# A gate tile two items earlier, the keys' third gate ahead of the fourth convolution, and a branch tile between the probability transposes of the last heads

**Profile.** The page is one execution under the profiler, slowest core; times in us unless marked ns, Lnnn a source line. Parts: engine busy times, 40 slices in busy tenths (PEclk is TensorE's granted clock), DMA queues, the critical chain, the costliest instruction groups (busy, mean ns, idle before and its releaser), DMA issues.

```text
span 292.9 us, 8629 instructions; the slowest of 8 cores (285.3 to 292.9 us)
## 1 busy us (share of the span) xinstructions
PE 270.7 (92%) x3553; PEld 223.4 (76%) x3553; DVE 133.8 (46%) x328; ACT 91.2 (31%) x200; POOL 4.4 (1%) x16
## 2 busy tenths in 40 slices
PE   5999999999995999999999798996999999999981
PEld 4776887888884788897877488985987777777940
DVE  0656664688877216845743401210254323333442
ACT  3486216441013456264234220000421111111141
POOL 1030100000000000000000000000000000000000
PEclk9999799999997799999989858897598888888998
DMA  6999954694899040489299999999999999991001
GB/s 186 215 307 348 338 178 159 216 269 147 265 279 314 9 143 0 147 271 295 65 302 286 304 343 347 331 351 338 330 336 340 340 329 285 349 332 77 2 2 36
DMA packets 11387, 69.66 MB, mean 238 GB/s; under 512 B 1295, under 2 KB 1551, under 8 KB 3413
## 3 DMA queue, kind: packets, MB, share of 16 engines
q1 hardware_dynamic: 11125, 68.83, 73.8%
q10 hardware_dynamic: 224, 0.28, 0.3%
HBM read 68.84 MB, written 0.26 MB: 236 GB/s over the span
## 4 chain that ended last, share of the span: by engine, by line
PE 70%; DVE 12%; issue 7%; ACT 7%; DMA 1%; DVEq 0%; ACTq 0%
PE ps L250 69%; DVE cacc L1013 2%; DMA par<-params 1%; ACT w_hi L632 1%; PE ps L254 1%; ACT dec L754 1%; DVE cacc L1011 1%; DVE ps L1008 1%; DVE qcv L1082 1%; ACT ps L703 1%; DVE cv L1191 1%; DVE w_lo L834 0%; DVE kmT L1022 0%; DVE rows L935 0%; DVE rows L947 0%
## 5 line engine op out<-in xcount | busy, mean ns | idle before, releaser
L250 PEld LDWEIGHTS ps<-h,w_slot 128*64 128x64 f32 (+1 forms) x1302 | 57.5, 161 | 7.2 <-issue 5.9
L250 PE MATMUL ps<-h,w_slot 128*64 128x66 f32 (+1 forms) x1302 | 59.2, 247 | 0.0
L250 PEld LDWEIGHTS ps<-h_own,w_slot 128*64 128x64 f32 x896 | 27.0, 138 | 2.6 <-issue 2.6
L250 PE MATMUL ps<-w_hi,hT_hi 128*128 128x512 f32 x64 | 26.5, 448 | 2.0 <-ACT w_hi L643 2.0
L250 PE MATMUL ps<-hT_hi,w_hi 128*128 128x512 f32 x64 | 28.1, 438 | 0.0
L250 PE MATMUL ps<-h_own,w_slot 128*64 128x66 f32 (+1 forms) x896 | 28.0, 223 | 0.0
L250 PE MATMUL ps<-hT_hi,w_lo 128*128 128x512 f32 x64 | 26.8, 419 | 0.0
L250 PE MATMUL ps<-hT_lo,w_hi 128*128 128x512 f32 x64 | 26.7, 417 | 0.0
L1191 DVE SCALAR_TENSOR_TENSOR cv<-ps,par,cv 128x64 f32<-128x64 f32 x88 | 18.9, 277 | 14.1 <-ACT cv L796 12.9
L250 PE MATMUL ps<-w_hi,hT_lo 128*128 128x512 f32 x64 | 25.2, 426 | 0.0
L250 PE MATMUL ps<-w_lo,hT_hi 128*128 128x512 f32 x64 | 25.2, 425 | 0.0
(11 more groups left out here) (216 smaller groups left out, 311.7 us busy)
## 6 DMA issues: line engine op xcount, KB each, us to landing
w_slot<-w SPq DMA_DIRECT2D x62, 1024.0 KB, 15.4
x_win<-xT SPq DMA_DIRECT2D x8, 256.0 KB, 7.8
w_slot<-w SPq DMA_DIRECT2D x4, 256.0 KB, 6.5
gF<-g_final SPq DMA_DIRECT2D x2, 128.0 KB, 15.6
par<-params ACTq DMA_DIRECT2D x1, 145.5 KB, 3.9
mask_f<-key_mask SPq DMA_DIRECT2D x1, 132.0 KB
wif<-w_if SPq DMA_DIRECT2D x1, 128.0 KB, 9.1
out<-out_sb SPq DMA_DIRECT2D x1, 128.0 KB, 2.4
```

Of the source, the lines that this page charges most:

```text
L250: return self.eng.matmul(out, lhsT, rhs, start=start, stop=stop)
```

**Starting point.**

| what | value |
| --- | --- |
| time, median of 2 runs | 293.09 us (292.46 to 293.73) |
| the profiled execution: its time, span of its slowest core | 294.56 us, 292.9 us |
| TensorE busy | 270.7 us, 92% of the span |
| VectorE, ScalarE busy | 133.8 us, 91.2 us |
| TensorE share of the chain that ended last | 70% |
| weight loads, all | 68.83 MB in one queue, 73.8% of its engines' span |
| three loads issued one behind the other | first at 53.75 us, last at 57.64 us; DMA busy share 1.01 from 56 to 64 us, at 317 and 279 GB/s |
| 86 to 90 us | TensorE busy 3.92 us, clock 0.81 |
| 90 to 94 us | TensorE busy 0.82 us, clock 0.79 |
| 100 to 106 us | TensorE busy 6.00 us, clock 1.00 |
| 160 to 166 us | TensorE busy 6.00 us, clock 0.92 |
| 166 to 171 us | TensorE busy 2.19 us, clock 0.59 |
| 171 to 180 us | TensorE busy 8.17 us, clock 0.81 |

**Computes.**

```python
h = rms_norm(x, norm_mix_g)
q_a,k_a,v_a,q_m,k_m,v_m,o_m,i_m,f_m,g_a,g_m = split(h @ w_in)
y_attn  = merge_heads(moba_attention(rope(q_a), rope(k_a), v_a)) @ w_branch_attn
qm, km  = split(silu(causal_dwconv([q_m, k_m], conv_mlstm)))      # width 4
hm      = rms_norm(mlstm_chunkwise(qm, km, v_m, i_m + i_bias, f_m + f_bias))
y_mlstm = (hm * sigmoid(o_m)) @ w_branch_mlstm
x = x + (sigmoid(g_a) * y_attn + sigmoid(g_m) * y_mlstm) @ w_out
x = x + (silu(gate) * up) @ w_down      # gate, up = split(causal_dwconv(rms_norm(x) @ w_up))
return rms_norm(x, norm_final_g)
```

**Patch.** The gate tile GM 1 (two halves of the depth) is computed after item 15, not after item 16. On VectorE the gate of the keys' third part (n = 2) is computed in item 15 ahead of the fourth convolution, not behind it, and the gate of the fourth part ahead of what else item 16 does; the code of the gate is the same, in a function. The branch tile BM 0 is computed after item 31, behind the transposes of heads 4 and 5 and ahead of those of heads 6 and 7, not after item 30. LOADS is derived from ORDER, and so the two tiles of GM 1 stand in it ahead of the first tile of KA, not behind it.

```diff
@@ between(i)
-          14: [("QM",)], 16: [("GM", 1, 0), ("GM", 1, 1)], 17: [("gcol",), ("decay",), ("expm",)], 18: [("cos",), ("sin",)],
+          14: [("QM",)], 15: [("GM", 1, 0), ("GM", 1, 1)], 17: [("gcol",), ("decay",), ("expm",)], 18: [("cos",), ("sin",)],
...
-          29: [("score", 4), ("score", 5), ("probT", 2), ("probT", 3)], 30: [("BM", 0)],
-          31: [("score", 6), ("score", 7), ("probT", 4), ("probT", 5)]}
+          29: [("score", 4), ("score", 5), ("probT", 2), ("probT", 3)], 31: [("score", 6), ("score", 7), ("probT", 4), ("probT", 5), ("BM", 0)]}
@@ VectorE
+            def gate_k(n):
+
+                dve.wait_ge(km_tanh, n + 1)
+                dve.scalar_tensor_tensor(kmT[:, n, :], B(("KM", n)), 1.0, cacc[:, n % 2, :], ALU.add, ALU.mult).then_inc(
+                    km_ready, 1)
+                dve.wait_ge(km_ready, n + 1)
+                dve.nop().then_inc(freesem(("KM", n)), 1)
...
+                    if 15 <= i < 17:
+                        gate_k(i - 13)
                     if m >= 0 and KV[u] == "KM":
                         tag, a = ("KM", m), cacc[:, m % 2, :]
...
-                    if 13 <= i < 17:
-
-                        n = i - 13
-                        dve.wait_ge(km_tanh, n + 1)
-                        dve.scalar_tensor_tensor(kmT[:, n, :], B(("KM", n)), 1.0, cacc[:, n % 2, :], ALU.add,
-                                                 ALU.mult).then_inc(km_ready, 1)
-                        dve.wait_ge(km_ready, n + 1)
-                        dve.nop().then_inc(freesem(("KM", n)), 1)
+                    if 13 <= i < 15:
+                        gate_k(i - 13)
```

**After the run.** The edit cost 1.5% of the run time.

| | before | after |
| --- | --- | --- |
| median of all runs | 294.11 us (10 runs) | 298.03 us (11 runs) |
| lowest | 292.46 us | 296.71 us |
| ratio | | 1.0153, 95% interval 1.0112 to 1.0194 |
| profiled execution: its time, span of the slowest core | 294.56 us, 292.9 us (core 3) | 297.07 us, 295.4 us (core 2) |

The change makes the kernel slower by 1.5%, about 4.5 us. In part of the executions, the profiled one of the kernel before among them, the clock of one die (cores 0 to 3 or 4 to 7) was lower than the other's; ratios here leave these out, and where too few others are left (two of the experiments) no ratio is given and the stretches of the trace are read instead.

A forecast was written before the change was run, and what follows sets the result against it. It took the VectorE and ScalarE chain to the decay exponentials as the next limit on TensorE around the key gates. Sum: 293.1 + 3.0 + 2.0 - 2.1 - 1.2 = 294.8 us, range 290.5 to 298.

The forecast's parts named there:

- the order of the loads: Weight queue: the rotary keys' first load comes third, not first, of three issued, so VectorE's split starts 2.1 us later.
- when the load lands: Rotary keys' first load: as third of a full queue, 3 MB at about 300 GB/s, it lands near 64.3 us.
- VectorE passes the lateness on in full: VectorE, from the split of the keys' weights to the fourth convolution: no slack, so the full 2.1 us is passed on.
- The third gate ahead of the fourth convolution: VectorE's chain to the decay exponentials: a gate of 0.69 us and a link lengthen it by 0.95 us.
- The removed wait: TensorE's 3.21 us ahead of the exp(-m) transpose goes, but the next limit, the sine transpose, follows 0.21 us behind.
- the clock took about 2 us: TensorE's slow clock (0.56) after the wait, which then cost little, now falls on items 19 and 20: about 2 us.
- The branch tile between the transposes: Last heads: BM 0 (2.09 us) fills a 2.10 us wait, saving 2.1 us, and perhaps 1.2 us of clock dip.

**Why the prediction's direction held and its size did not.**

The prediction was 294.8 us, 1.7 us more than before, with a range up to 298.0 us. The measured median was 298.03 us, just above that, at a ratio of 1.0153 (about 4.5 us more than before). The main cause of the outcome is one that it had named, the order of the loads, at less than half of what it cost. The weight loads follow the item list, so a gate tile moved two items forward took its two 1 MB loads past the rotary keys' first load. With the old load order put back in the changed kernel and nothing else, the ratio fell from 1.0153 to 1.0007; with the load order alone put into the kernel before, it was 1.0256.

- **The step that failed: when the load lands.** The prediction took 3 MB at about 300 GB/s from the first of three issues, which put the load at 64.3 us, 14.4 us after a matmul of the gate rows at 49.87 us that all kernels share, and the split on VectorE 2.1 us later than before. Measured, ScalarE got the load 16.9 us after that matmul (median of the cores, 14.9 to 17.6), and VectorE's split came 4.5 us later (18.91 instead of 14.40 us). From the first issue, 3.9 us after that matmul, 3.1 MB took 13.0 us, which is 242 GB/s. The trace of the kernel before already had this time: the load that stood third there was issued at 57.65 us and landed 8.9 us later, at 66.6 us, 16.7 us after the same matmul (15.6 to 17.9 us over the cores). The queue was not full but empty when the first of the three was issued at 53.75 us. No byte moved until 54.5 us, then 3.1 MB took until 66.0 us at 275 GB/s, and the landing came after that. On core 2 of the changed kernel, with the first issue at 56.21 us, nothing moved for 2.3 us, then the bytes went at 345 GB/s, and the landing at 69.3 us came 1.8 us behind them. Core 3 before (three stretches, the last two columns are DMA share and GB/s, and the third load's issue, whose last number is the us to its landing), then core 2 after:

```profile
53.00:54.50 1.50, 1.50 (x33) 1.09 (x34) 1.22 (x3) 0.81 (x2) 0.00 (x0) 1.00 0.00 0
54.50:66.00 11.50, 11.50 (x209) 10.08 (x206) 8.40 (x18) 6.01 (x6) 0.00 (x0) 0.94 0.94 275
66.00:66.50 0.50, 0.50 (x24) 0.50 (x22) 0.50 (x2) 0.00 (x0) 0.00 (x0) 1.00 0.00 0
w_slot<-w SPq DMA_DIRECT2D x1, 1024.0 KB, 8.9
...
56.20:58.50 2.30, 2.30 (x82) 2.30 (x83) 1.23 (x2) 2.13 (x3) 0.00 (x0) 1.00 0.00 0
58.50:67.50 9.00, 9.00 (x137) 7.62 (x134) 6.17 (x16) 0.88 (x2) 0.00 (x0) 1.00 0.92 345
```

- **That VectorE passes the lateness on in full was right.** On the core profiled before, VectorE was busy with the gate rows until 64.3 us. ScalarE began its split 9.57 us after the gate-rows matmul and took 1.9 us for it, and VectorE came to its own at 14.40 us, so that 2.8 us were hidden: of the load's 7.3 us of lateness 4.5 us were left. Beyond that nothing gives. From the split to the gate of the mLSTM queries it took 21.0 us in every kernel run.
- **The third gate ahead of the fourth convolution: 0.95 us forecast, 1.0 us measured.** With this alone changed the sine transpose came 15.42 instead of 14.43 us behind the gate of the queries.
- **The removed wait was worth nothing, as forecast, and the clock took about 2 us, as forecast.** TensorE no longer stood 3.21 us ahead of the exp(-m) transpose, but 4.90 us ahead of the cosine and 3.20 us ahead of the sine transpose: the first waits for VectorE's copy of the gate columns (gcol), the second for ScalarE's decay exponentials, at the end of the chain of both engines. The granted clock was 0.50 from 104 to 112 us, and the stretch from the sine transpose to the first mLSTM score, in which TensorE never stands, grew from 5.97 to 8.11 us. With the gate tile moved alone, loads in the old order, the sine transpose stood where it had, this stretch grew to 7.54 us, and the kernel slowed by 0.6% (0.1 to 1.1%): the gate tile's new place is a loss even without the load.
- **The branch tile between the transposes: 3.3 us forecast, 4.2 us measured, so undersized.** It filled the wait of 2.10 us, and the clock there was 1.00 (171 to 180 us, where the last heads now stand) instead of 0.59 (166 to 171 us before). With this tile moved alone, the stretch between the transposes of the two branches' outputs (hm, then attention) fell from 26.86 to 22.64 us, and 3.5 us (standard error 0.6 us) of that reached the end on cores 4 to 7.

The measured sum of these terms is 4.5 + 1.0 + 2.1 - 4.2 = 3.4 us of the 4.5 us. The rest is open. The spread of the cores does not supply it: the split came 14.4 us after the gate rows on all cores before and 16.9 to 19.6 us after them in the changed kernel, but the whole way from the gate rows to the attention transpose grew by 2.6 us both for the median core (127.45 to 130.09 us) and for the latest (128.50 to 131.08 us); that this is less than 3.4 us comes of adding up medians of parts. The two profiled executions differ by 2.5 us, 294.56 against 297.07 us. So the traces show where these 2.5 us lie, and not what the other executions took beyond them.

**What to carry to other kernels.**

Where the order of the loads is derived from the order of the work, a tile moved forward moves its loads too: list the queue before and after, and price each load that falls back by the landing that the trace of before shows for the load in its new place, and not by bytes over a rate. Here that landing, 66.6 us, stood in the trace, and the estimate by the rate said 64.3 us. A wait that is removed is worth only its distance to the next limit; here, on the core profiled, the next one lay 0.21 us behind it, and the idle time came back at a place where the slow clock behind it could no longer hide. Filling a wait with work that is ready, as the branch tile did here, can pay more than the wait: 2.1 us of wait and about as much of the clock's dip behind it.

**What the runs showed of the hardware.**

A load that is third in the queue takes far longer than one at its head. On the core profiled before, the keys' load was issued at 53.75 us and its split began at 59.15 us, 5.4 us later, with two more issued behind it; the third of them landed 8.9 us after its issue. As the last of the three the keys' load was issued at 60.1 us on the core profiled after and arrived at 69.3 us, 9.2 us later. Out of an empty queue the first byte moved 0.75 us after the issue in the one trace and 2.3 us after it in the other. The Trainium skill states in "DMA: Bandwidth & Descriptors", section "Queues, rings and completion order", that the descriptors of one issuing engine are consumed in ring order on each DMA engine; the two times agree with that.

TensorE's clock fell while it was busy, shortly after a wait of only 1.56 us with small products behind it. The granted clock was 1.00 from 90 to 95 us, through the wait, 0.69 from 95 to 96 us and 0.50 from 96 to 98 us. These rows of the changed kernel's core 2 show the products of 512 columns of item 18, at first 0.23 us apart and then 0.43 us apart:

```profile
94.55 0.39 PE L249 MATMUL ps<-hT_lo,w_hi 128*128 128x512 f32 x1
94.78 0.40 PE L249 MATMUL ps<-hT_hi,w_lo 128*128 128x512 f32 x1
95.02 0.39 PE L249 MATMUL ps<-hT_hi,w_hi 128*128 128x512 f32 x1
95.25 0.51 PE L249 MATMUL ps<-hT_lo,w_hi 128*128 128x512 f32 x1
95.55 0.63 PE L249 MATMUL ps<-hT_hi,w_lo 128*128 128x512 f32 x1
95.98 0.63 PE L249 MATMUL ps<-hT_hi,w_hi 128*128 128x512 f32 x1
```

The Trainium skill gives in "TensorE: Matmul & The Clock Gate", section "Wait — 56ns, not 53.3ns?", 426.7 ns from start to start for 512 columns at 1.2 GHz and 215.7 ns at 2.4 GHz. The trace agrees at the lower level (0.43 us) and shows 0.23 us at the higher.
